# The first unit of the second block: mean square and power per chunk of tokens, third slab between the two chunks' operands

**Profiler page.** How to read it: one execution, slowest core, us unless ns; L and a number is a source line. 1 busy time by engine, 2 the same in 40 slices (tenths; PEclk the granted TensorE clock), 3 DMA queues, 4 the chain that set the end, 5 groups by cost and what they waited for, 6 DMA issues and landing times.

```text
span 1568.5 us, 20466 instructions
## 1 busy us (share of the span) xinstructions
PE 1537.0 (98%) x7540; PEld 1175.6 (75%) x7540; DVE 834.4 (53%) x1114; ACT 706.1 (45%) x1147; POOL 88.6 (6%) x158
## 2 busy tenths in 40 slices
PE   8999999999999999999999999999999999999998
PEld 7876444877544588888888888888888888888886
DVE  4665215476422745556567555555555656755554
ACT  5662112683212434445374544454444546554443
POOL 2320000050000000000100000000000020000000
PEclk9999999999999999999999999999999999999999
DMA  7536997545699555556535656546555652655551
GB/s 243 201 119 261 409 412 279 168 167 211 277 416 413 200 190 183 187 193 203 161 109 187 197 187 193 186 146 212 189 187 179 208 185 87 221 188 184 187 190 57
DMA packets 165986, 328.31 MB, mean 209 GB/s; under 512 B 8874, under 2 KB 106896, under 8 KB 152992
## 3 DMA queue, kind: packets, MB, share of 16 engines
q1 hardware_dynamic: 164992, 323.52, 59.5%
q0 software_dynamic: 928, 3.89, 0.8%
HBM read 326.33 MB, written 1.05 MB: 209 GB/s over the span
## 4 chain that ended last, share of the span: by engine, by line
PE 92%; DVE 2%; ACT 2%; DMA 1%; issue 1%; DVEq 0%; POOL 0%; SPq 0%; POOLq 0%; ACTq 0%
PE bank L439 23%; PE bank L441 23%; PE bank L440 23%; PE bank L1198 7%; PE bank L1246 3%; PE bank L833 1%; PE bank L1158 1%; PE bank L1159 1%; PE bank L1254 1%; PE bank L862 1%; PE bank L1255 1%; DMA sb_xT<-exp_w_down 1%; PE bank L910 1%; DMA sb_raw<-w_in 1%; DVE sb_wlo L435 1%
## 5 line engine op out<-in xcount | busy, mean ns | idle before, releaser
L435 DVE TENSOR_TENSOR sb_wlo<-sb_raw,sb_whi 128x1024 fp32r<-128x1024 f32 (+2 forms) x419 | 483.3, 1197 | 345.3 <-ACT sb_whi L428 341.2
L428 ACT ACTIVATE sb_whi<-sb_raw 128x1024 fp32r<-128x1024 f32 (+2 forms) x419 | 407.9, 1027 | 318.5 <-PE bank L441 307.3
L439 PE MATMUL bank<-sb_whi,sb_op_hi 128*128 128x512 f32 (+2 forms) x1216 | 476.9, 392 | 6.4 <-DVE sb_op_lo L1982 3.5
L441 PE MATMUL bank<-sb_whi,sb_op_lo 128*128 128x512 f32 (+2 forms) x1216 | 469.2, 386 | 0.0
L440 PE MATMUL bank<-sb_wlo,sb_op_hi 128*128 128x512 f32 (+2 forms) x1216 | 468.5, 385 | 0.0
L439 PEld LDWEIGHTS bank<-sb_whi,sb_op_hi 128*128 128x128 f32 x1216 | 229.7, 189 | 53.5 <-issue 4.3
L441 PEld LDWEIGHTS bank<-sb_whi,sb_op_lo 128*128 128x128 f32 x1216 | 229.4, 189 | 46.4
L440 PEld LDWEIGHTS bank<-sb_wlo,sb_op_hi 128*128 128x128 f32 x1216 | 229.9, 189 | 43.0
L439 PE MATMUL bank<-sb_whi,sb_lat_hi 128*128 128x512 f32 (+2 forms) x456 | 175.7, 385 | 1.0 <-DVE sb_wlo L435 1.0
L441 PE MATMUL bank<-sb_whi,sb_lat_lo 128*128 128x512 f32 (+2 forms) x456 | 174.5, 383 | 0.0
L440 PE MATMUL bank<-sb_wlo,sb_lat_hi 128*128 128x512 f32 (+2 forms) x456 | 174.4, 382 | 0.0
(11 more groups left out here) (260 smaller groups left out, 1332.5 us busy)
## 6 DMA issues: line engine op xcount, KB each, us to landing
sb_raw<-ffn_w SPq DMA_DIRECT2D x264, 512.0 KB, 4.3
sb_moe<-exp_w_gate_up SPq DMA_DIRECT2D x50, 1024.0 KB, 8.6
sb_raw<-w_in SPq DMA_DIRECT2D x84, 512.0 KB, 4.7
sb_moe<-exp_w_down SPq DMA_DIRECT2D x26, 1024.0 KB, 8.6
sb_raw<-w_out SPq DMA_DIRECT2D x32, 512.0 KB, 4.2
sb_per_block<-exp_w_gate_up SPq DMA_DIRECT2D x8, 1024.0 KB, 7.8
sb_xT<-exp_w_gate_up SPq DMA_DIRECT2D x6, 1024.0 KB, 9.3
sb_xT<-exp_w_down SPq DMA_DIRECT2D x4, 1024.0 KB, 11.1
```

Source lines behind the costliest of these rows:

```text
L428: nc.scalar.activation(h, r, ACT.Copy).then_inc(hi_made.sem, 1)
L435: nc.vector.tensor_tensor(o, r, h.bitcast(F32), ALU.subtract).then_inc(lo_made.sem, 1)
L439: nc.tensor.matmul(ps, hi, wh, start=first, stop=False)
L441: return nc.tensor.matmul(ps, lo, wh, start=False, stop=last)
```

**Starting point.**

- time, median of 3 runs: 1567.66 us (1567.39 to 1568.59)
- time of the profiled execution: 1570.28 us
- its span: 1568.5 us
- PE busy: 1537.0 us, 98% of the span
- DVE busy: 834.4 us, 53%
- ACT busy: 706.1 us, 45%
- chain of waits: share of PE: 92%
- granted TensorE clock, mean: 0.997

**Task.**

```python
def rms_norm_2(x, g):
    x32 = x.astype(jnp.float32)
    y = x32 * lax.rsqrt(jnp.mean(x32 * x32, axis=-1, keepdims=True) + EPS)
    return (y * g.astype(jnp.float32)).astype(x.dtype)

def swiglu(u, w1, w3, w2):
    return (jax.nn.silu(u @ w1) * (u @ w3)) @ w2

for l in range(DEPTH):
    h = h + 0.5 * swiglu(rms_norm_2(h, ffn1_norm[l]), ffn1_w1[l], ffn1_w3[l], ffn1_w2[l])
    ...
```

**Change tried.** In the first layer of the second block, ScalarE squares chunk 0 right behind the two halves of chunk 0's operand and chunk 1 behind those of chunk 1, and the high part of slab 2 is made between the two chunks' operands. VectorE makes the mean square of chunk 0 ahead of chunk 1's operand and that of chunk 1 behind the low part of slab 2. GpSimd takes two powers of one column each. ScalarE waits for the second power only ahead of the second chunk's SiLU. The second layer keeps its order.

```diff
+        first_ss, first_rstd = signal("first_ss"), signal("first_rstd")
...
+            pool.wait_ge(first_ss.sem, 1)
+            nc.gpsimd.tensor_tensor(rms2[:, 0:1], ss2[:, 0:1], half[:, 0:1], ALU.pow).then_inc(first_rstd.sem, 1)
+            pool.wait_ge(G["ss"].sem, G["ss"].after(0, 1))
+            nc.gpsimd.tensor_tensor(rms2[:, 1:2], ss2[:, 1:2], half[:, 0:1], ALU.pow).then_inc(G["rstd"].sem, 1)
             for l in range(DEPTH):
-                rms(l, 0)
+                if l > 0:
+                    rms(l, 0)
                 rms(l, 1)
...
-            def units_hi(S, l, base, per_layer, j0, count, n0, col, more=True):
+            def units_hi(S, l, base, per_layer, j0, count, n0, col, more=True, second=lambda: None):
...
                 silu(0, num(j0 + 1), (0,))
                 ahead(j0 + 3, 0)
+                second()
                 silu(0, num(j0 + 1), (1,))
                 ahead(j0 + 4, 0)
...
                         i.then_inc(G["op_hi"].sem, 1)
+                        if h == 1:
+                            nc.scalar.activation(proj[:, ch, GA:GA + D], x[:, ch, :], ACT.Square, accum_out=ss_raw2[:, ch:ch + 1]).then_inc(G["ss_raw"].sem, 1)
+                        if n == 1:
+                            moe_done(act, DEPTH, last_use(WHI_SLOT[2]), 1)
+                            hi2(l, 2)
+                    act.wait_ge(first_rstd.sem, 1)
                 else:
                     operand_hi_k(0)
-                squares(0)
-                moe_done(act, DEPTH, last_use(WHI_SLOT[2]), 1)
-                hi2(l, 2)
-                wait(G, "rstd", l, 1)
-                units_hi(G, l, BASE2, S2, 0, NU2, 0, column)
+                    squares(0)
+                    hi2(l, 2)
+                    wait(G, "rstd", l, 1)
+                units_hi(G, l, BASE2, S2, 0, NU2, 0, column, second=lambda: wait(G, "rstd", l, 1))
...
                 if l == 0:
+                    def mean_square(ch):
+                        wait(G, "ss_raw", l, ch + 1)
+                        return ts(ss2[:, ch:ch + 1], ss_raw2[:, ch:ch + 1], 1.0 / D, RMS_EPS, ALU.mult, ALU.add)
+
+                    mean_square(0).then_inc(first_ss.sem, 1)
                     scaled_lo(1)
+                    moe_done(dve, DEPTH, last_use(WLO_SLOT[2]), 1)
+                    lo2(l, 2)
+                    mean_square(1).then_inc(G["ss"].sem, 1)
                 else:
                     operand_lo_k(0, TPB, (0, 1))
                     last_part()
                     lo2(l, 1)
                     operand_lo_k(0, TPB, (2, 3))
-                mean_squares(0)
-                moe_done(dve, DEPTH, last_use(WLO_SLOT[2]), 1)
-                lo2(l, 2)
+                    mean_squares(0)
+                    lo2(l, 2)
                 following = units_lo(G, l, BASE2, S2, 0, NU2, 0, column)
```

**Forecast.** The prediction took TensorE to bound the kernel. Idle of 1.94 us, slow transposes of 0.46 us and slow clock of 2.5 us sum to 4.9 us, less if a small gap stays: 1563.0 us, range 1561.8 to 1566.0.

**Outcome.** The edit hardly moved the run time (-0.20%).

| | before | after |
|---|---|---|
| time, median of 10 runs each | 1567.97 us | 1564.74 us |
| lowest and highest | 1565.68 to 1571.0 us | 1563.93 to 1566.09 us |
| profiled execution, its span | 1568.5 us | 1562.9 us |
| PE busy | 1537.0 us | 1532.9 us |
| granted clock, mean | 0.997 | 0.998 |

The ratio of the times is 0.9980, with a 95% interval of 0.9970 to 0.9989. The medians differ by 3.2 us, the two spans by 5.6 us.

The account below looks back on a forecast made before the run.

Parts of the forecast that it names:

- a sum of 4.9 us: At the first unit's turn: 1.94 us of idle, 0.46 us of slow transposes and 2.5 us of slow clock.
- the line of 0.2%: Whole kernel: chances 0.80 faster by over 0.2%, 0.16 within 0.2%, 0.04 slower.
- ScalarE's queue sets the wait: Second chunk's SiLU starts only at 544.14, because ScalarE first makes a slab's high part, 1.99 us from 542.25.
- the square of chunk 0 and the high part of slab 2 fit: Ahead of chunk 1's operand: about 1.2 and 2.0 us of work fit into ScalarE's 4.74 us of idle time.
- the second SiLU would start as TensorE ends the unit: First unit: second SiLU starts near 542.4 us, activation ready near 543.5, when the zero products end.
- Its first term: Behind the first unit's products: TensorE's 1.94 us of idle ahead of the four transposes is saved.
- 0.46 us for slow transposes: First unit's transposes take 1.11 us, against 0.65 us at the same turn of the second layer.
- 5.20 x 0.48 = 2.5 us of slow clock: Products behind the first unit's transposes run 5.20 us at a granted clock of 0.52; 2.5 us saved.
- the clock might fall although the wait closes: Behind the first unit: likelier half failure, gap closes but clock falls, 2 us gained, 1565.6 us.
- the way to lose: Between the chunks: ScalarE blocks on slab 2's data or buffer, TensorE idles some 3 us, about 1571 us; slower: 0.04.
- the gain would reach the end: After the first unit: what follows is bound by TensorE, so the gain should reach the kernel's end.

Follow-up runs that it names:

- the two comparisons: The changed kernel against the kernel before, timed twice without further edit: ratio 0.9980 (0.9970 to 0.9989), then 0.9984 (0.9975 to 0.9993).
- the second trace of the changed kernel: The changed kernel run again with no edit, against the kernel before: 1565.09 us against 1568.18 us, ratio 0.9984.

**Why the prediction was right in its way and too large in one term.**

The forecast was 1563.0 us, with a range from 1561.8 to 1566.0, and 1564.74 us were measured. The forecast gain of 4.7 us came from a sum of 4.9 us, and 3.2 us came. The ratio of 0.9980 lies on the line of 0.2% that the prediction drew between a gain and no change, and its interval of 0.9970 to 0.9989 lies on both sides of it.

The main cause of the 3.2 us is a wait of 1.94 us of TensorE behind the first unit's products, which the change closes. Before, ScalarE made the high part of a slab ahead of the second chunk's SiLU, VectorE then had a low part ahead of the product with the gate, and TensorE's four transposes waited for that product. Closing the wait gives back 1.84 us. About 1.3 us more on average remain, and the traces put them down to TensorE's clock, which fell to its lower level during that wait in two of three traces of the kernel before and in neither trace of the kernel after.

The numbers that show it are the times between two points: the start of the four products with zeros that TensorE runs behind the first unit, and the start of the same ones in the last feed-forward part. The kernel after takes 839.40 us in both of its traces, and the kernel before 844.13, 842.69 and 841.24 us in three. The third of these kept its clock, so its 1.84 us are the wait alone. The medians by themselves do not size the clock's part: the 95% intervals of the two comparisons (gains of 1.7 to 4.7 us and of 1.1 to 3.9 us) both contain 1.84 us.

Point by point:

- The prediction said that ScalarE's queue sets the wait, and that the square of chunk 0 and the high part of slab 2 fit into ScalarE's 4.74 us of idle time ahead of chunk 1's operand. The second half was right: they took 3.1 us there (529.56 to 532.65), and chunk 1's operand was not late. The first half was not all of it. Before, the second SiLU ended at 544.60, and VectorE's product with the gate started at 544.95, behind a low part of 1.22 us that ran from 543.81. So the last third of a microsecond was VectorE's queue.
- It said that the second SiLU would start as TensorE ends the unit, and the activation be ready as the products with zeros end: right. The transposes start 1.22 us behind the start of those products, where it was 3.14 us, and no idle time is ahead of them.
- Its first term, 1.94 us of idle time: about right in size, 1.84 us between the two points.
- Its terms of 0.46 us for slow transposes and 5.20 x 0.48 = 2.5 us of slow clock: this step failed in its size. The 3.0 us were read from one execution and taken for the price of each. Three traces of the unchanged kernel lost 2.89, 1.45 and 0 us to the clock behind the same wait. The trace that the prediction read was the dearest of the three. The link between the wait and the clock is well supported: where the clock fell it was already below 1.00 while TensorE stood still. With eight products of no use put into the wait of the kernel before, and the wait as long, the one trace kept the clock at 1.00 and the median was 1566.84 us, 1.3 us less than before, though the interval of its ratio (0.9986 to 1.0004) leaves that gain open.
- That the clock might fall although the wait closes: it did not. Two traces of the changed kernel keep 1.00 there.
- That slab 2's raw data or its buffer could be missing between the chunks, the way to lose: it did not happen. ScalarE began slab 2's high part at 530.60, as soon as it was free of the square.
- That the gain would reach the end: right. Behind the second of the two points the traces before and after both have 182.03 us left.

Could the profiled execution's own time have warned of this? Only in part. It was 1570.28 us, 2.3 us above the median of the ten runs, and its clock loss of 2.89 us is 1.4 us above the mean of the three traces. But against the second trace (1567.69 us) 1.15 us of the excess arose ahead of the first unit, and the third trace, with no loss of clock behind the wait, took 1567.39 us, only 0.6 us below the median.

The parts of the change are not worth the same. With the high part of slab 2 put back behind the squares, and the rest kept, the wait was 0.58 us and the kernel took 1565.25 us, 0.16 us more than with the whole change; between the two points it took 0.55 us more. With only that high part moved, the wait was still 1.82 us, since the joint power then held the first SiLU. The kernel took 1567.74 us, 0.4 us less than before, which is within the noise. So the mean square and power of chunk 0, ready at 535.09 us, before chunk 1's operand is complete at 536.73, do most of it.

The Trainium skill, in "TensorE: Matmul & The Clock Gate", section "Part 1: The HAM clock gate", says that the gate runs on a schedule of its own which is not reset when a kernel starts, and that the same kernel therefore has a different number of slow products at its start from one run to another. The three traces of one program show such a variation in the middle of a kernel: 2.89, 1.45 and 0 us behind waits of 1.94, 1.94 and 1.95 us.

What stays open: what decides in a given execution whether and for how long the clock falls was not found. The burst of transfers behind the wait does not decide it: the kernel with the filled wait had a DMA share of 0.98 over 7 us, and the third trace of the kernel before one of 1.00 over 4 us, both at a clock of 1.00. How often the kernel before loses its clock here is known only from three traces. The mean granted clock of a run does not tell, as it also counts low clock elsewhere: in the second trace of the changed kernel it is 0.997, with 0.91 over the first 20 us and 0.88 over the last stretch from 1540 us on.

**What to carry to other kernels.**

A wait of the bounding engine cost its own length in all three traces here. What the clock loses behind it is a second term that one trace does not size: read it from several executions. A profiled execution's distance from the median is a hint that it was a dear one, but other stages scatter by as much. When a wait ends at the last item of a queue, ask which items of that queue could run in an idle time earlier on the same engine, and which scalar the items behind them need. Here a square and a slab's high part, 3.1 us together, moved into idle time, and a power per chunk, of one column each, let the first SiLU start at 537.65 us instead of 541.89. Before moving work alone, look for the next thing the queue would wait for: with only the slab's high part moved, the queue ran into the joint power.

**What the runs showed of the hardware.**

Waits of 1.94 and 1.95 us behind a busy TensorE either dropped its clock to 1.2 GHz, for about 3 or 7 us, or did not drop it at all, in one and the same program. A wait of 1.82 us dropped it for about 3 us in the one trace with such a wait, and a wait of 0.58 us left it at 2.4 GHz in one trace. The fall came before the wait was over: one microsecond in which TensorE did nothing had a clock of 0.85 in one trace and 0.90 in another, and 1.00 in the third.

GpSimd's power of 128x2 took 0.70 us as a rule, and 1.63 us in the kernel where only the high part of slab 2 was moved. There it started at 539.90 beside VectorE's tensor_tensor of two operands in SBUF, whose first piece ran from 539.72 to 540.94. It ended at 541.53, 0.59 us behind that piece. That trace has six such powers and these two pieces (shortest, median and longest in ns):

```profile
L725 POOL TENSOR_TENSOR sb_small<-sb_small,sb_half x6: 696/704/1632, 539.9 to 1380.4; 128x2 f32<-128x2 f32 x6
```

```profile
L435 DVE TENSOR_TENSOR sb_wlo<-sb_raw,sb_whi x2: 1218/1222/1226, 539.7 to 540.9; 128x1024 fp32r<-128x1024 f32 x2
```

The Trainium skill, in "SBUF — State Buffer", section "Who interferes with whom", says that a VectorE instruction with two inputs in SBUF contends with a GpSimd instruction that reads SBUF, over a pair of ports that one holds exclusively. The 1.63 us agree with it, but the two pieces were not longer than usual, and no run here varied the overlap by itself. In the changed kernel a power of one column started at 539.79 and took 0.54 us, and VectorE's next such piece started at 540.02, inside it, and took its usual 1.22 us.
